# One change to a fused transformer kernel: the high-weight products of a half block before its low-weight products

## Chip, cores and metric

The kernel runs on one core of one Trainium2 chip. The metric is device time in microseconds of one execution, median of the runs; lower is better.

## What is computed

Two transformer blocks run over 256 tokens of width 2048, all in float32. The first block has two attention branches, a gated merge and then a mixture of 16,384 experts (PEER). The part that the change touches is the start of that mixture: the queries and the first expert table.

```
def peer_ffn(h, w_q, sub_keys, expert_u, expert_v):
    hf = h.reshape(t, d)
    q = (hf @ w_q).reshape(t, PEER_HEADS, 2, PEER_HALF)
...
        a = jax.nn.gelu(jnp.einsum('chkd,cd->chk', expert_u[ec], hc))
        w = (gc * a).astype(hc.dtype)
        return jnp.einsum('chk,chkd->cd', w, expert_v[ec])
```

## The kernel before

Every weight matrix is streamed through the core in blocks of 128 x 1024 floats, in one fixed order of 1,034 blocks (`STREAM`): projections, attention outputs, `w_qp` (expert queries, 32 blocks), `w_u` (first expert table, 256 blocks), `w_v` (second expert table, 256 blocks), then the second model part. Instead of gathering experts the kernel multiplies all of them and weights the results with routed gates.

To keep float32 accuracy with the one-pass `fp32r` products of TensorE, each operand is split into a high part (rounded) and a low part (the rest). SyncE loads a raw block into one of four slots. ScalarE copies it to `hi` (line 1065), VectorE subtracts to get `lo` (line 1504), each in two halves of 512 columns; `hi_ready` and `lo_ready` count the halves. There are two slots of `hi` and `lo`, so four half blocks. `block_used` is raised by the last product that reads a half block and lets ScalarE write that half again; SyncE reloads a raw slot when `lo_ready` says that it has been read.

In most stages the tokens are the stationary operand and the weights stream through, three products of 512 columns for each piece: high x high, low weights x high tokens, high weights x low tokens (lines 603 to 605, and 902 to 904 for `w_v`). In `w_qp` and `w_u` the roles are turned. The stationary operand is a 128 x 128 piece of the weights, and the tokens (`xt`: high and low part side by side, 256 + 256 columns) stream. Then the high weights take one product of 512 columns (line 832), whose two halves are high and low tokens, and the low weights one of 256 (line 833). Each half block has four such pieces, so eight products, and TensorE waits once, for the low part, ahead of them. For `w_qp` the four pieces go to four PSUM banks; for `w_u` all sixteen pieces of an expert tile add into one bank (6 or 7 by turns).

`w_u` has 128 tiles of 2 blocks: 86 are written out one by one, since VectorE does the routing (top-16 searches) beside them and GpSimd scatters the gates, and 42 run in a loop. ScalarE copies the right half of the tile's bank (`u_low`, line 1315), VectorE adds the left half and scales, ScalarE applies gelu. The order on each engine is fixed by program order. The sequence numbers of waits are constants in the written-out part and are worked out in registers in the loop.

Of the kernel before, what the change touches and what calls it, by code (L numbers as in the profile page):

```python
# [20 lines left out]
P = 128  # L21
T = 256
# [7 lines left out]
W = 512  # L30
# [51 lines left out]
QP_BANKS = [(0, 1, 6, 7), (2, 3, 4, 5)]  # L82
# [8 lines left out]
def qp_tile(k):  # L91

    return 2 * HOME_QP[k // 2] + k % 2
# [20 lines left out]
def build(nc, a, out, x2_dram, gates_dram):  # L114
    with ExitStack() as ctx:
# [3 lines left out]
        def sem(name):  # L119
            return ctx.enter_context(nc.semaphore(name))  # L120
# [6 lines left out]
        xt = xt_t[:, :].rearrange("p (k w t) -> p k w t", k=16, w=2)  # L127
        xt_hi, xt_lo = xt[:, :, 0], xt[:, :, 1]
# [138 lines left out]
        bank = [ctx.enter_context(nc.psum_tensor(f"bank{b}", [P, 512], F32)) for b in range(8)]  # L267
# [9 lines left out]
        hi_ready = sem("hi_ready")  # L277
        lo_ready = sem("lo_ready")
        block_used = sem("block_used")
# [282 lines left out]
        def _(pe):  # L562
# [253 lines left out]
            def beside_qp(slot):  # L816

                if slot in (13, 21, 29, 37):
                    qp_scores(slot // 8 - 1)
                if slot == 13:  # L820
                    pe.wait_ge(tm_ready, ready.next())
                    for t in range(2):
                        mm = pe.transpose(bank[7][:, t * P:t * P + P], REP[:, t], ident[:, :])
                    mm.then_inc(rstd_turned, 1)
# [1 line left out]
            first_h2 = turns.n - 6  # L826
            feed = late_feeder("h2", x2_there)

            def weights_by_tokens(acc, h_, l_, s, k, first, last):

                tile = qp_tile(k)
                pe.matmul(acc[:, :], h_[:, s], xt[:, tile].rearrange("p w t -> p (w t)"), start=first, stop=False)  # L832
                return pe.matmul(acc[:, 0:T], l_[:, s], xt_hi[:, tile], start=False, stop=last)  # L833

            for c in range(4):
                for q in range(8):
                    b = FIRST["w_qp"] + 8 * c + q
                    if c == 0:
                        feed(q)
                        pe.wait_ge(turn_out, first_h2 + q + 1)  # L840
                        if q == 0:
                            pe.wait_ge(chunk_out, FIRST_CHUNK["w_qp"] - 1)
                    if c == 1 and q == 0:
                        pe.wait_ge(chunk_out, FIRST_CHUNK["w_qp"])
                        pe.wait_ge(turn_out, turns.n)
                    if c >= 2 and q == 0:
                        pe.wait_ge(qpt_out, 4 * (c - 1))
                        pe.wait_ge(score_out, 2 * (c - 1))
                        pe.wait_ge(rstd_taken, 1)
                    h_, l_ = hi[b % 2], lo[b % 2]  # L850
                    for kk in range(2):
                        pe.wait_ge(lo_ready, 2 * b + kk + 1)
                        for n in range(4):
                            s = slice(kk * W + n * P, kk * W + n * P + P)
                            mm = weights_by_tokens(bank[QP_BANKS[c % 2][n]], h_, l_, s, 2 * q + kk, q == 0 and kk == 0,
                                                   q == 7 and kk == 1)
                        mm.then_inc(block_used, 1)
                    beside_qp(8 * c + q)

            def expert_u(j, i):  # L860
                g = FIRST_CHUNK["w_u"] + j
                if i is None and j < 2:
                    pe.wait_ge(qpt_out, 4 * 3)
                else:
                    pe.wait_ge(added, j - 1 if i is None else i * 2 + (j - 1))
                for q in range(2):
                    b = FIRST["w_u"] + 2 * j + q
                    h_, l_ = hi[b % 2], lo[b % 2]
                    for kk in range(8):
                        if kk % 4 == 0:  # L870
                            there = 2 * b + kk // 4 + 1
                            pe.wait_ge(lo_ready, there if i is None else i * 8 + there)
                        k = 8 * q + kk
                        s = slice(kk * P, kk * P + P)
                        mm = weights_by_tokens(bank[6 + g % 2], h_, l_, s, k, k == 0, k == 15)
                        if kk % 4 == 3:
                            mm.then_inc(block_used, 1)
                    if i is None:
                        beside_qp(32 + 2 * j + q)

            for j in range(ROUTE_TILES):
                expert_u(j, None)
            with pe.Fori(0, (N_EXPERT_TILES - ROUTE_TILES) // 2) as i:
                for j in range(2):
                    expert_u(ROUTE_TILES + j, i)
# [1638 lines left out]
```

## Time and profile before

| | |
|---|---|
| median of 3 runs | 3052.89 us (3052.17 to 3053.32) |
| profiled execution, its own time | 3050.78 us |
| its span in the profile | 3049.0 us |
| mean granted clock of TensorE | 0.999 |
| TensorE busy (products / loads of weights) | 3019.8 us (99%) / 2518.6 us (83%) |
| VectorE, ScalarE, GpSimd busy | 2104.6, 1603.7, 478.9 us |

PE is TensorE's product row, PEld its loads of weights, DVE VectorE, ACT ScalarE, POOL GpSimd, SP SyncE. Products are pipelined and their ends are modelled, so neighbouring products overlap in the records, and the distance from start to start says what one costs. The two lines of the change run from 681.7 us to 1503.1 us of the span.

### The profile page before, as it was taken

What the parts mean: (1) busy time and instruction counts of PE and PEld (TensorE: products, weight loads), DVE (VectorE), ACT (ScalarE), POOL (GpSimd) and SP (SyncE); (2) the same over time, 40 slices, a digit from 0 to 9 for tenths busy, and PEclk for the clock granted to TensorE, in tenths of its full rate; (3) what the DMA queues carried; (4) which work ended last, traced back from release to release, by engine and by line L of the source; (5) the groups of instructions that cost most, each with busy time, mean ns of one, the idle gap of its engine ahead of it and who ended that gap; (6) DMA issues with size and microseconds to landing.
All of it is one profiled execution on the core that took longest, in us unless ns stands there. A gap on an engine that the chain in (4) does not pass through costs nothing.

```text
span 3049.0 us, 45687 instructions
## 1 busy us (share of the span) xinstructions
PE 3019.8 (99%) x14774; PEld 2518.6 (83%) x14774; DVE 2104.6 (69%) x4141; ACT 1603.7 (53%) x2956; POOL 478.9 (16%) x335
## 2 busy tenths in 40 slices
PE   8999999999999999999999999999999999999999
PEld 7888887788888888888888888888878888887887
DVE  5568777766888888766666666666665776678865
ACT  5445564554555555555555555555564445556654
POOL 0000000000087777770000000000000000000000
PEclk9999999999999999999999999999999999999999
DMA  7877554566577777776666666666566556654355
GB/s 239 258 255 240 178 166 139 179 188 203 179 187 187 187 187 187 187 186 192 229 213 214 209 208 214 206 219 215 187 188 194 181 161 192 194 180 131 119 159 180
DMA packets 198303, 588.01 MB, mean 193 GB/s; under 512 B 54689, under 2 KB 55329, under 8 KB 197137
## 3 DMA queue, kind: packets, MB, share of 16 engines
q1 hardware_dynamic: 149920, 539.82, 56.8%
q0 software_dynamic: 47936, 46.06, 7.8%
q8 instruction: 80, 1.31, 0.2%
q14 instruction: 63, 0.51, 0.1%
q10 hardware_dynamic: 304, 0.30, 0.0%
HBM read 565.00 MB, written 21.10 MB: 192 GB/s over the span
## 4 chain that ended last, share of the span: by engine, by line
PE 94%; DVE 4%; DMA 1%; issue 1%; ACT 1%; SPq 0%; DVEq 0%; ACTq 0%
PE bank L832 18%; PE bank L603 13%; PE bank L605 13%; PE bank L604 13%; PE bank L833 9%; PE bank L902 8%; PE bank L903 8%; PE bank L904 8%; PE bank L573 1%; DVE lo L1504 1%; PE bank L668 1%; PE bank L680 0%; DVE nmax L1673 0%; DMA raw<-in_w_narrow 0%; DMA raw<-in_w_att 0%
## 5 line engine op out<-in xcount | busy, mean ns | idle before, releaser
L1065 ACT ACTIVATE hi<-raw 128x512 fp32r<-128x512 f32 (+1 forms) x2042 | 1284.6, 632 | 1347.9 <-PE bank L605 617.3
L1504 DVE TENSOR_TENSOR lo<-raw,hi 128x512 fp32r<-128x512 f32 (+1 forms) x2042 | 1388.6, 692 | 806.0 <-ACT hi L1065 772.0
L832 PE MATMUL bank<-xt,hi 128*128 128x512 f32 x2304 | 813.6, 398 | 0.1
L603 PE MATMUL bank<-hi,xt 128*128 128x512 f32 (+1 forms) x1924 | 767.9, 399 | 8.1 <-DVE lo L1504 7.9
L605 PE MATMUL bank<-hi,xt 128*128 128x512 f32 (+1 forms) x1924 | 750.0, 390 | 0.0
L604 PE MATMUL bank<-lo,xt 128*128 128x512 f32 (+1 forms) x1924 | 747.9, 389 | 0.0
L833 PE MATMUL bank<-xt,lo 128*128 128x256 f32 x2304 | 646.5, 281 | 0.0
L832 PEld LDWEIGHTS bank<-xt,hi 128*128 128x128 f32 x2304 | 432.8, 188 | 107.3 <-issue 0.4
L456 POOL DMA_INDIRECT gates_scratch<-picked,place x256 | 421.9, 1648 | 270.5 <-DVE picked L2034 164.6
L833 PEld LDWEIGHTS bank<-xt,lo 128*128 128x128 f32 x2304 | 435.1, 189 | 0.0
L603 PEld LDWEIGHTS bank<-hi,xt 128*128 128x128 f32 x1924 | 362.6, 188 | 83.6 <-issue 9.9
L605 PEld LDWEIGHTS bank<-hi,xt 128*128 128x128 f32 x1924 | 362.1, 188 | 77.0
L604 PEld LDWEIGHTS bank<-lo,xt 128*128 128x128 f32 x1924 | 363.0, 189 | 69.9
L902 PE MATMUL bank<-hi,w_hi 128*128 128x512 f32 x1024 | 406.0, 396 | 1.3 <-issue 1.3
L903 PE MATMUL bank<-lo,w_hi 128*128 128x512 f32 x1024 | 406.0, 396 | 0.0
L904 PE MATMUL bank<-hi,w_lo 128*128 128x512 f32 x1024 | 405.9, 396 | 0.0
L902 PEld LDWEIGHTS bank<-hi,w_hi 128*128 128x128 f32 x1024 | 192.9, 188 | 48.6 <-issue 1.6
L904 PEld LDWEIGHTS bank<-hi,w_lo 128*128 128x128 f32 x1024 | 192.9, 188 | 47.0
L903 PEld LDWEIGHTS bank<-lo,w_hi 128*128 128x128 f32 x1024 | 192.9, 188 | 47.0
L466 POOL DMA_DIRECT2D xt<-gates_scratch x31 | 23.3, 753 | 625.6 <-DVE hall L1714 504.1
L573 PE MATMUL bank<-ident,hall 128*128 128x128 f32 x398 | 61.3, 279 | 3.8 <-DVE xt L1571 2.6
L573 PEld LDWEIGHTS bank<-ident,hall 128*128 128x128 f32 x398 | 50.2, 144 | 15.7 <-issue 1.9
(224 smaller groups left out, 1552.4 us busy)
## 6 DMA issues: line engine op xcount, KB each, us to landing
raw<-in_w_u SPq DMA_DIRECT2D x256, 512.0 KB
raw<-in_w_v SPq DMA_DIRECT2D x256, 512.0 KB
raw<-in_w_ein SPq DMA_DIRECT2D x128, 512.0 KB
raw<-in_w_oin SPq DMA_DIRECT2D x72, 512.0 KB
raw<-in_w_att SPq DMA_DIRECT2D x64, 512.0 KB
raw<-in_w_gate SPq DMA_DIRECT2D x64, 512.0 KB
gates_scratch<-u_low POOLq DMA_DIRECT2D x16, 1024.0 KB, 7.4
raw<-in_w_out SPq DMA_DIRECT2D x32, 512.0 KB
```

The costliest lines, as they stand in the source:

```text
L456: gp.indirect_dma_start(cells, bass.IndirectOffsetOnAxis(ap=place[:, c:c + 1], axis=0), picked[:, c:c + 1], None, compute_op=ALU.add).then ...
L573: mm = pe.transpose(dst[:, k * T + t * P:k * T + t * P + P], tile[t], ident[:, :])
L603: pe.matmul(acc, xh, h_[:, s], start=first, stop=False)
L604: pe.matmul(acc, xh, l_[:, s], start=False, stop=False)
L605: mm = pe.matmul(acc, xl, h_[:, s], start=False, stop=last)
L832: pe.matmul(acc[:, :], h_[:, s], xt[:, tile].rearrange("p w t -> p (w t)"), start=first, stop=False)
L833: return pe.matmul(acc[:, 0:T], l_[:, s], xt_hi[:, tile], start=False, stop=last)
L902: pe.matmul(acc, wh, h_[:, s], start=first, stop=False)
L903: pe.matmul(acc, wh, l_[:, s], start=False, stop=False)
L904: mm = pe.matmul(acc, wl, h_[:, s], start=False, stop=last)
L1065: act.activation(hi[d][:, c], raw[s][:, c], ACT.Copy).then_inc(hi_ready, 2 // parts)
L1504: dve.tensor_tensor(lo[d][:, c], raw[s][:, c], hi[d][:, c].bitcast(F32), ALU.subtract)\
```

## The change

`weights_by_tokens` is divided into `high_by_tokens` and `low_by_tokens`. Per half block TensorE now waits for the high part, issues the four products of high weights (512 columns each), waits for the low part, and issues the four of low weights (256 columns each). The last low product still raises `block_used`. Nothing changes on the other engines.

```diff
-            def weights_by_tokens(acc, h_, l_, s, k, first, last):
-                tile = qp_tile(k)
-                pe.matmul(acc[:, :], h_[:, s], xt[:, tile].rearrange("p w t -> p (w t)"), start=first, stop=False)
-                return pe.matmul(acc[:, 0:T], l_[:, s], xt_hi[:, tile], start=False, stop=last)
+            def high_by_tokens(acc, h_, s, k, first):
+                pe.matmul(acc[:, :], h_[:, s], xt[:, qp_tile(k)].rearrange("p w t -> p (w t)"), start=first, stop=False)
+            def low_by_tokens(acc, l_, s, k, last):
+                return pe.matmul(acc[:, 0:T], l_[:, s], xt_hi[:, qp_tile(k)], start=False, stop=last)
...
                     for kk in range(2):
+                        parts = [slice(kk * W + n * P, kk * W + n * P + P) for n in range(4)]
+                        pe.wait_ge(hi_ready, 2 * b + kk + 1)
+                        for n in range(4):
+                            high_by_tokens(bank[QP_BANKS[c % 2][n]], h_, parts[n], 2 * q + kk, q == 0 and kk == 0)
                         pe.wait_ge(lo_ready, 2 * b + kk + 1)
                         for n in range(4):
-                            s = slice(kk * W + n * P, kk * W + n * P + P)
-                            mm = weights_by_tokens(bank[QP_BANKS[c % 2][n]], h_, l_, s, 2 * q + kk, q == 0 and kk == 0,
-                                                   q == 7 and kk == 1)
+                            mm = low_by_tokens(bank[QP_BANKS[c % 2][n]], l_, parts[n], 2 * q + kk, q == 7 and kk == 1)
                         mm.then_inc(block_used, 1)
...
-                    for kk in range(8):
-                        if kk % 4 == 0:
-                            there = 2 * b + kk // 4 + 1
-                            pe.wait_ge(lo_ready, there if i is None else i * 8 + there)
-                        k = 8 * q + kk
-                        s = slice(kk * P, kk * P + P)
-                        mm = weights_by_tokens(bank[6 + g % 2], h_, l_, s, k, k == 0, k == 15)
-                        if kk % 4 == 3:
-                            mm.then_inc(block_used, 1)
+                    for half in range(2):
+                        there = 2 * b + half + 1
+                        tiles = range(4 * half, 4 * half + 4)
+                        pe.wait_ge(hi_ready, there if i is None else i * 8 + there)
+                        for kk in tiles:
+                            high_by_tokens(bank[6 + g % 2], h_, slice(kk * P, kk * P + P), 8 * q + kk, 8 * q + kk == 0)
+                        pe.wait_ge(lo_ready, there if i is None else i * 8 + there)
+                        for kk in tiles:
+                            mm = low_by_tokens(bank[6 + g % 2], l_, slice(kk * P, kk * P + P), 8 * q + kk,
+                                               8 * q + kk == 15)
+                        mm.then_inc(block_used, 1)
```

## Rows read from the trace of the kernel before

**Rows 1.** Page: busy time of TensorE, and granted clock in 40 slices.
```profile
PE 3019.8 (99%) x14774; PEld 2518.6 (83%) x14774; DVE 2104.6 (69%) x4141; ACT 1603.7 (53%) x2956; POOL 478.9 (16%) x335
...
PEclk9999999999999999999999999999999999999999
```

**Rows 2.** Page: the chain that ended last, by engine and by line.
```profile
PE 94%; DVE 4%; DMA 1%; issue 1%; ACT 1%; SPq 0%; DVEq 0%; ACTq 0%
PE bank L832 18%; PE bank L603 13%; PE bank L605 13%; PE bank L604 13%; PE bank L833 9%; PE bank L902 8%; PE bank L903 8%; PE bank L904 8%; PE bank L573 1%; DVE lo L1504 1%; PE bank L668 1%; PE bank L680 0%; DVE nmax L1673 0%; DMA raw<-in_w_narrow 0%; DMA raw<-in_w_att 0%
```

**Rows 3.** Groups of lines, 681.6 to 1503.1 us; last column idle before, releaser.
```profile
L832 PE MATMUL bank<-xt,hi 128*128 128x512 f32 x2304 | 813.6, 398 | 0.1
L833 PE MATMUL bank<-xt,lo 128*128 128x256 f32 x2304 | 646.5, 281 | 0.0
...
L1504 DVE TENSOR_TENSOR lo<-raw,hi 128x512 fp32r<-128x512 f32 x576 | 393.3, 693 | 188.9 <-ACT hi L1065 166.3 <-issue 16.4 <-DVE hall L1945 0.6
L1065 ACT ACTIVATE hi<-raw 128x512 fp32r<-128x512 f32 x575 | 362.6, 632 | 363.0 <-PE bank L833 339.1 <-issue 20.5 <-DMA raw<-in_w_qp 2.7
```

**Rows 4.** Timeline, TensorE, one half block from the last product before: start, us, what.
```profile
1401.05 0.28 PE L833 MATMUL bank<-xt,lo 128*128 128x256 f32 x1
1401.16 0.40 PE L832 MATMUL bank<-xt,hi 128*128 128x512 f32 x1
1401.39 0.28 PE L833 MATMUL bank<-xt,lo 128*128 128x256 f32 x1
1401.51 0.40 PE L832 MATMUL bank<-xt,hi 128*128 128x512 f32 x1
1401.75 0.28 PE L833 MATMUL bank<-xt,lo 128*128 128x256 f32 x1
1401.87 0.40 PE L832 MATMUL bank<-xt,hi 128*128 128x512 f32 x1
1402.11 0.28 PE L833 MATMUL bank<-xt,lo 128*128 128x256 f32 x1
1402.22 0.40 PE L832 MATMUL bank<-xt,hi 128*128 128x512 f32 x1
1402.45 0.28 PE L833 MATMUL bank<-xt,lo 128*128 128x256 f32 x1
1402.57 0.40 PE L832 MATMUL bank<-xt,hi 128*128 128x512 f32 x1
```

**Rows 5.** Timeline, TensorE: first and last start of 16 pairs.
```profile
1100.12 0.40 PE L832 MATMUL bank<-xt,hi 128*128 128x512 f32 x1
...
1105.77 0.40 PE L832 MATMUL bank<-xt,hi 128*128 128x512 f32 x1
```

**Rows 6.** Timeline, all engines, the end of the stage before `w_v`.
```profile
1498.13 0.69 DVE L1504 TENSOR_TENSOR lo<-raw,hi 128x512 fp32r<-128x512 f32 x1 [0.73 <-ACT hi L1065]
...
1501.51 0.40 PE L832 MATMUL bank<-xt,hi 128*128 128x512 f32 x1
1501.51 0.19 PEld L833 LDWEIGHTS bank<-xt,lo 128*128 128x128 f32 x1
...
1502.81 0.28 PE L833 MATMUL bank<-xt,lo 128*128 128x256 f32 x1
...
1504.37 0.47 PE L902 MATMUL bank<-hi,w_hi 128*128 128x512 f32 x1 [1.29 <-issue]
```

**Rows 7.** Busy time in two stretches: from:to, length, PE, PEld, DVE, ACT, POOL, clock, DMA.
```profile
1600.00:2200.00 600.00, 600.00 (x2562) 482.36 (x2561) 367.26 (x642) 302.97 (x534) 17.39 (x24) 1.00 0.66 209
100.00:200.00 100.00, 100.00 (x443) 82.84 (x442) 56.90 (x84) 46.14 (x74) 6.69 (x6) 1.00 0.81 258
```

**Rows 8.** Timeline, TensorE, first projection: first of ten 320-column products, and what follows.
```profile
23.60 0.31 PE L605 MATMUL bank<-hi,xt 128*128 128x320 f32 x1
...
25.07 0.38 PE L573 MATMUL bank<-ident,hall 128*128 128x128 f32 x2
```

**Rows 9.** Timeline, TensorE: sixteen 128-column products of the key scores, and what follows.
```profile
722.10 1.95 PE L812 MATMUL bank<-hall 128*128 128x128 f32 x16
723.88 0.38 PE L823 MATMUL bank<-ident,hall 128*128 128x128 f32 x2
```

## Prediction

> **What bounds the kernel now.** I read the page first. TensorE is busy for 99% of the span at full granted clock [rows 1], and the chain that ended last runs through it for 94%, 27% of the span in the two lines that the change touches [rows 2]. So the question is what the 821 us stretch of those two lines does. In its groups of lines TensorE sat idle for 0.1 us ahead of 2,304 high products and 0.0 ahead of as many low ones [rows 3]: no product there ever waits for its weights. ScalarE and VectorE, which split the weights, are idle for 363 and 189 us of the same stretch, and almost all of it is put down to TensorE's line 833 and to each other. They are held back by TensorE, not the other way round. The busy times of the two product groups (813.6 and 646.5 us) add up to more than the stretch, since records of neighbouring products overlap; a mean of 398 or 281 ns is therefore no price. What a product costs is the distance from its start to the next start.
>
> These distances are in the timeline. From a high product (512 columns) to the low one behind it the half block of [rows 4] shows 0.23, 0.24, 0.24, 0.23 us, from a low one (256 columns) to the next high one 0.12, 0.12, 0.11, 0.12. Over sixteen pairs, from 1100.12 to 1105.77, it is 5.65 / 16 = 353 ns a pair [rows 5]. I take 235 for high-low and 118 for low-high. A half block is four pairs, 1.41 us, and 576 of them (64 of query weights, 512 of expert weights) make 813 us of the 821.
>
> **The waits.** Removed: 576 waits for the low part ahead of the whole half block. Added: 576 for the high part ahead of the high products, and the old wait moves between the fourth high and the first low product. The new wait can let TensorE start earlier only where it now stands waiting, and that is at most 0.1 us in all [rows 3]. The high part is no nearer to being late: in the last half block of the stretch the low part was written by 1498.13 + 0.69 = 1498.82, and its first high product starts at 1501.51, 2.7 us later [rows 6]. With half blocks of 1.41 us that is almost two of them in hand. Gain of the earlier start: 0 to 0.1 us.
>
> Cost of a wait that is already met: across the end of a half block the distance from the last low product at 1401.05 to the next high one at 1401.16 is 0.11 us, as at the places without a wait (0.11 to 0.12) [rows 4]. The timeline rounds to 10 ns, so the bound from above is 10 ns x 576 = 5.8 us; I take 0, because the 16-pair mean, with its four waits, is no longer than four pairs chosen inside one half block. In the looped part of the expert stage (42 of the 128 tiles) the new wait also needs a value worked out by TensorE's own queue; the same 2.7 us cover it. If that cover were gone, each wait would show in full, and the engine would have to fall behind by 2.7 us first. Behind the waiting instruction stand only the low products of the same half block, and then ScalarE, which waits for the last of them.
>
> **What is not moved in time.** The last product of a half block is a low one before and after, and the count that frees the half block is raised by it. ScalarE's split, VectorE's subtraction, SyncE's loads of raw blocks (released by the subtraction), ScalarE's copy of the low half of the accumulator and the chain over the 1.29 us gap before the value stage all hang on that same product [rows 6]. The high products of a tile now end about 4 x 118 = 470 ns before the last low one; nothing is released by that. So no transfer and no engine is moved, and the number of products, loads of weights and columns stays the same.
>
> **The order.** This is what remains: per half block four high-low and four low-high distances become three high-high, one high-low, three low-low and one low-high. The change is 3 x (HH + LL - 353) ns per half block, 1,728 times (HH + LL - 353) in all. Neither HH nor LL stands in this stage, so I bound them by the nearest rows.
>
> HH: in the long run of the value stage, products of 512 columns follow each other at 600 / 2562 = 234 ns, in the looped part of the input projection at 100 / 443 = 226 [rows 7]. So HH lies between 226 and the 235 that a high product takes now. I take 234, the stage with the same half blocks, splits and rates beside it.
>
> LL: no row has two products of 256 columns and one-pass operands in a row. The nearest are those of 320 columns in the first projection, ten of them from 23.60 to 25.07: 147 ns each [rows 8]. At the full granted clock of that stretch, 2.4 GHz, 64 columns fewer are 27 ns, so LL is 120. From below: sixteen 128-column products with a load each, from 722.10 to 723.88, take 111 ns apiece [rows 9], the shortest distance at which loads of full tiles were seen. From above: the value stage's 234 is 21 ns over the 213 that 512 columns take at 2.4 GHz; the same surplus on 107 ns for 256 columns gives 128.
>
> With 234 and 120 the pair is 354, one nanosecond over now: 1,728 x 1 ns = +1.7 us, and with a surplus that belongs to each product whatever its neighbour it is exactly 0. Corners: 226 + 111 = 337 gives -16 x 1.728 = -28 us, 235 + 128 = 363 gives +10 x 1.728 = +17 us.
>
> Is each low product's stream long enough to hide the next load? Now, too, four loads of a half block lie behind low products and four behind high ones, and that count stays. The run of four is new: 118 to 120 ns for one load and one product, with no long product between. The sixteen of [rows 9] show that such a couple can go in 111 ns, sixteen times in a row, so at 118 nothing should be short.
>
> The Trainium skill speaks against the change here: its page TensorE: Matmul & The Clock Gate, section Back-to-back issue gap, with the step-by-step part ahead of it, has the sequencer spend about 62 ns on each matmul when the hardware decoder is off, and lets that bind where the array's work is shorter. If a load costs as much, a low product takes 124 ns, and an estimate by that page is HH + LL = 358, +5 x 1.728 = +9 us; the 111 ns of [rows 9] speak against it.
>
> **The sum** is made against the profiled execution, 3050.8 us with a span of 3049.0; the median of the runs is 3052.9, 2.1 us more. Waits 0, order 0 to +1.7, earlier start -0.1: 3050.8 becomes 3051 to 3052.5, in medians 3053 to 3054.5. I predict 3053.5.
>
> **Rivals.**
> Faster: runs of equal products settle into the short rhythm of the input projection. HH 226 and LL 120 make 346, so -7 x 1.728 = -12 us, 3041. For it: every row of consecutive 512-column products is at or below today's 235, and the 226 of [rows 7] holds over 443 products. Against it: the value stage never reached that rhythm in 600 us.
> Slower: the low run is short of cover. Each load has only a low product's stream to hide behind, four times in a row, and LL grows to 128 with HH at 234: 362, +9 x 1.728 = +16 us, 3068. It decides from LL = 123 on (HH at 234). For it: no row shows such a run; against it, [rows 8, 9].
> Slower, another way: TensorE's own queue can't hand over a load and a product within a low product's stream. It needs the 2.7 us in hand to be used up as well [rows 6], which one low run of 470 ns can't do; if it did, LL would be the queue's time for two instructions, of which the rows give only that it is at most 111 ns [rows 9], so at worst the same bound of 128 and 3068. The page of the Trainium skill named above is what would put it at 124.
> The change does nothing that its wait is for: this is part of my forecast, since TensorE waits for no weights there.
>
> **How the numbers follow.** 0.2% is 6.1 us, about what a measurement of this kernel tells from no change; it is reached when HH + LL moves by only 3.5 ns, less than the 8 ns between the two stages of [rows 7]. That is why "same" does not get more. No change within 0.2%: 0.52. Faster (the short rhythm, and part of it): 0.27. Slower: 0.21, of it short cover 0.14, the queue 0.04 and waits near their 5.8 us bound 0.03. The likeliest case's own range is 3048 to 3058; the range for 8 in 10 reaches to both rivals, 3040 to 3068.
>
> **What would show it.** In the profile after: no new idle ahead of the high or low products; low products at 118 to 121 ns apart, high ones at 233 to 236, pair of one each near 354; the stretch of both lines 821 us long; the same 1.29 us gap before the value stage. It would be wrong if HH or LL moved by over 3 ns, or if a gap stood at the switch from high to low in each half block.

## The result, and the profile after

| | before | after |
|---|---|---|
| median of 20 runs each, the two kernels in alternation | 3052.97 us (3049.02 to 3053.97) | 3047.77 us (3044.37 to 3049.44) |
| ratio of the two, 95% interval | | 0.9986 [0.9979, 0.9992] |
| span of the profiled execution | 3049.0 us | 3046.1 us |
| first high to last low product | 681.7 to 1502.8: 821.1 us | 683.6 to 1499.9: 816.3 us |

The changed kernel is faster by 5.2 us, 0.14%, and the interval excludes 1. The forecast was no change, 3053.5 us. This comparison has the kernel before only at the slower of two levels that it turned out to have (3052 and 3038 us, see the experiments on its two rhythms); at the faster one it beats the changed kernel. The two profiled spans differ by only 2.9 us because the stretch begins 1.9 us later in the second one; ahead of it nothing was changed, and over all executions of this study its start varies between 681.4 and 685.9 us. The length of the stretch is the steadier measure.

The page of the changed kernel: busy times, clock, chain by engine. They answer to [rows 1, 2].
```profile
PE 3016.4 (99%) x14774; PEld 2521.5 (83%) x14774; DVE 2102.9 (69%) x4141; ACT 1603.6 (53%) x2956; POOL 490.2 (16%) x335
...
PEclk9999999999999999999999999999999999999999
...
PE 95%; DVE 4%; issue 1%; ACT 0%; DMA 0%; SPq 0%; DVEq 0%; ACTq 0%
```

Its groups of lines from 683.4 to 1500.3 us, which answer to [rows 3]; line 831 is now the high product, 835 the low one, 1071 ScalarE's split and 1510 VectorE's.
```profile
L831 PE MATMUL bank<-xt,hi 128*128 128x512 f32 x2304 | 629.2, 394 | 0.0
...
L1510 DVE TENSOR_TENSOR lo<-raw,hi 128x512 fp32r<-128x512 f32 x576 | 392.8, 692 | 185.9 <-ACT hi L1071 180.3 <-DVE hall L1951 0.4
L835 PE MATMUL bank<-xt,lo 128*128 128x256 f32 x2304 | 366.5, 281 | 0.0
L1071 ACT ACTIVATE hi<-raw 128x512 fp32r<-128x512 f32 x575 | 362.2, 632 | 358.0 <-PE bank L835 354.5 <-DMA raw<-in_w_qp 2.7 <-PE bank L605 0.7
```

No idle time ahead of the products, as before, and ScalarE and VectorE are held back as much as before. The busy time of the product groups has fallen (629.2 from 813.6, 366.5 from 646.5) with hardly any gain behind it: a group's busy time counts overlapping records of one line once, and in a run of four they overlap for longer. This is why the text ahead went by starts.

The first and last start in the view of each line (minimum, median and maximum of the modelled duration, then first and last start):
```profile
L831 PE MATMUL bank<-xt,hi x2304: 387/396/481, 683.6 to 1499.3; 128*128 128x512 f32 x192
```
```profile
L835 PE MATMUL bank<-xt,lo x2304: 274/281/285, 684.5 to 1499.9; 128*128 128x256 f32 x192
```

The timeline of TensorE, which answers to [rows 4, 5]. Four products of one line stand in one row; the start of the next row is what counts.
```profile
1100.05 1.09 PE L831 MATMUL bank<-xt,hi 128*128 128x512 f32 x4
1100.98 0.64 PE L835 MATMUL bank<-xt,lo 128*128 128x256 f32 x4
1101.46 1.09 PE L831 MATMUL bank<-xt,hi 128*128 128x512 f32 x4
...
1111.28 0.40 PE L831 MATMUL bank<-xt,hi 128*128 128x512 f32 x1
```

A high run of four lasts 0.93 us from its first start to the first low product, a low run 0.47 to 0.48. Eight half blocks, from 1100.05 to 1111.28, take 11.23 us, 1404 ns each. The prediction had 937 + 478 = 1415 ns for it (three times 234, 235, three times 120, 118), and the kernel before has 1412 to 1413. So 576 x (1404 - 1412) = -4.6 us, close to the -4.8 us of the stretch. Taken apart over 569 half blocks of the trace, the start distances by place in the half block are 234, 234, 232, 228 for the high and 118, 120, 119, 118 for the low products, against 236 and 117 by turns before.

The end of the stretch, which answers to [rows 6], has the same gap of 1.29 us:
```profile
1499.52 0.64 PE L835 MATMUL bank<-xt,lo 128*128 128x256 f32 x4
...
1501.45 0.47 PE L908 MATMUL bank<-hi,w_hi 128*128 128x512 f32 x1 [1.29 <-issue]
```

The value stage and the input projection, which answer to [rows 7], have the same rates (600 / 2563 = 234 ns, 100 / 443 = 226 ns):
```profile
1600.00:2200.00 600.00, 600.00 (x2563) 482.36 (x2562) 366.52 (x640) 302.98 (x534) 16.95 (x24) 1.00 0.66 209
100.00:200.00 100.00, 100.00 (x443) 82.81 (x442) 56.62 (x84) 46.30 (x74) 6.67 (x6) 1.00 0.80 256
```

### The profile page after: what moved, and what is told of

It reads as the page before. It is cut to its first block, busy times and chain, and to the rows that moved or that the text cites. A ratio compares the mean times of both kernels' runs of the same rounds, so it can differ in the third digit from the quotient of the medians.

```text
span 3046.1 us, 45687 instructions
## 1 busy us (share of the span) xinstructions
PE 3016.4 (99%) x14774; PEld 2521.5 (83%) x14774; DVE 2102.9 (69%) x4141; ACT 1603.6 (53%) x2956; POOL 490.2 (16%) x335
## 4 chain that ended last, share of the span: by engine, by line
PE 95%; DVE 4%; issue 1%; ACT 0%; DMA 0%; SPq 0%; DVEq 0%; ACTq 0%
PE bank L831 18%; PE bank L603 14%; PE bank L605 13%; PE bank L604 13%; PE bank L835 9%; PE bank L908 8%; PE bank L910 8%; PE bank L909 8%; PE bank L573 1%; DVE lo L1510 1%; PE bank L668 1%; PE bank L680 0%; DVE nmax L1679 0%; DMA raw<-in_w_narrow 0%; PE bank L690 0%
## 5 line engine op out<-in xcount | busy, mean ns | idle before, releaser
L831 PE MATMUL bank<-xt,hi 128*128 128x512 f32 x2304 | 629.2, 394 | 0.0
L456 POOL DMA_INDIRECT gates_scratch<-picked,place x256 | 433.3, 1692 | 266.4 <-DVE picked L2040 151.6
L831 PEld LDWEIGHTS bank<-xt,hi 128*128 128x128 f32 x2304 | 393.8, 189 | 52.8
L835 PEld LDWEIGHTS bank<-xt,lo 128*128 128x128 f32 x2304 | 353.5, 189 | 49.1
L835 PE MATMUL bank<-xt,lo 128*128 128x256 f32 x2304 | 366.5, 281 | 0.0
```

The source lines that it names most:

```text
L456: gp.indirect_dma_start(cells, bass.IndirectOffsetOnAxis(ap=place[:, c:c + 1], axis=0), picked[:, c:c + 1], None, compute_op=ALU.add).then ...
L831: pe.matmul(acc[:, :], h_[:, s], xt[:, qp_tile(k)].rearrange("p w t -> p (w t)"), start=first, stop=False)
L835: return pe.matmul(acc[:, 0:T], l_[:, s], xt_hi[:, qp_tile(k)], start=False, stop=last)
```

## Experiments: wait or order

**order_only.** Edit: the changed kernel's order with the old, single wait.

```diff
-                        pe.wait_ge(hi_ready, 2 * b + kk + 1)
+                        pe.wait_ge(lo_ready, 2 * b + kk + 1)
                         for n in range(4):
                             high_by_tokens(...)
-                        pe.wait_ge(lo_ready, 2 * b + kk + 1)
                         for n in range(4):
```
(and the same for `w_u`)

> Order of the changed kernel (four high, four low products per half block), with the single wait for the low part ahead of all eight, as before. Theory A, the order of stream lengths sets the distances and waits cost and give nothing: the stretch of the two product lines is 816.3 us long as in the changed kernel (821.1 before), the time 3048 us. Rival B, the gain comes from the early wait for the high part: 821 us, 3053 us.

Measured: 3047.5 us (12 runs, 3045.5 to 3049.4). Stretch 683.4 to 1500.0, 816.6 us:
```profile
L831 PE MATMUL bank<-xt,hi x2304: 387/396/481, 683.4 to 1499.4; 128*128 128x512 f32 x192
```
```profile
L835 PE MATMUL bank<-xt,lo x2304: 274/281/285, 684.4 to 1500.0; 128*128 128x256 f32 x192
```

**waits_only.** Edit: the kernel before with `pe.wait_ge(hi_ready, ...)` added ahead of `pe.wait_ge(lo_ready, ...)`, products by turns.

> Order of the kernel before (high and low product by turns), with a wait for the high part added ahead of the one for the low part in each half block. Theory A: stretch 821.1 us, 3053 us, so 576 more met waits cost under 0.5 us. Rival B: if the extra wait itself changes how TensorE's queue runs, the stretch comes near 816 us; if each costs 10 ns, 827 us.

Measured: 3052.1 us (12 runs; ten at 3048.9 to 3053.8, two at 3038.7 and 3039.2, on which below). Stretch 684.8 to 1505.9, 821.1 us:
```profile
L831 PE MATMUL bank<-xt,hi x2304: 389/398/478, 684.8 to 1505.7; 128*128 128x512 f32 x192
```
```profile
L835 PE MATMUL bank<-xt,lo x2304: 274/281/284, 685.0 to 1505.9; 128*128 128x256 f32 x192
```

Theory A holds and rival B falls, by the stretches: the order alone gives the whole gain, the waits neither give nor cost anything (the stretch has the 821.1 us of before with 576 waits more). The ratios of the total times to the kernel before are too wide to say it here, 0.9994 [0.9981, 1.0008] and 0.9998 [0.9983, 1.0012], since that kernel itself ran in two ways beside them.

## Experiments: what in the order

**pairs.** Edit: per half block, with one wait,

```python
for low, n in ((0, 0), (0, 1), (1, 0), (1, 1), (0, 2), (0, 3), (1, 2), (1, 3)):
```

> Two high, two low, two high, two low products per half block, one wait for the low part ahead. Theory A1, a price for each transition whatever came earlier (high-high 234 ns, high-low 228, low-low and low-high 118.5): a half block is 1398 ns, 5 to 6 less than in the changed kernel, the stretch 813 us, the time 3045 us. Theory A2, the distance falls only along a run of long products (234, 234, 232, 228 by position): two at a time stay at 234, a half block is 1410 ns, the stretch 820 us, the time 3052 us.

Measured: 3042.6 us (12 runs, 3040.4 to 3044.3), ratio to before 0.998 [0.9966, 0.9994]; stretch 682.1 to 1493.2, 811.1 us. Two high and two low products:
```profile
1399.92 0.63 PE L831 MATMUL bank<-xt,hi 128*128 128x512 f32 x2
1400.39 0.39 PE L835 MATMUL bank<-xt,lo 128*128 128x256 f32 x2
1400.62 0.62 PE L831 MATMUL bank<-xt,hi 128*128 128x512 f32 x2
1401.09 0.40 PE L835 MATMUL bank<-xt,lo 128*128 128x256 f32 x2
1401.32 0.63 PE L831 MATMUL bank<-xt,hi 128*128 128x512 f32 x2
```

From 1399.92 to 1401.32 it is 1.40 us for eight products. The 1398 ns of A1 was nearer than the 1410 of A2, but that was luck. By place in the run, over the whole stretch, the distances are 233 and 233 for the two high products and 115 and 116 for the two low ones, 1395 ns a half block. A1 had 228 for a high product ahead of a low one, and that did not come; the high ones stay near 234, as A2 said. What neither theory had is the low products behind a pair of high ones, 0.23 us for two.

**block8.** Edit: eight high products of a block, then its eight low ones.

> Eight high products and then eight low ones per whole block (waits: high part at each half, then low part at each half). Theory A1 (price per transition): 7 x 234 + 228 + 8 x 118.5 = 2814 ns a block, 1407 a half, 3 more than in the changed kernel: stretch 818 us, time 3050 us. Theory A2 (settling along a run): the last four high products go on at 227, so 2785 ns a block, 1392 a half: stretch 809 us, time 3041 us.

Measured: 3044.7 us (12 runs, 3041.7 to 3046.3), ratio 0.9989 [0.9974, 1.0003]; stretch 684.1 to 1496.8, 812.7 us:
```profile
1401.91 2.00 PE L831 MATMUL bank<-xt,hi 128*128 128x512 f32 x8
1403.76 1.11 PE L835 MATMUL bank<-xt,lo 128*128 128x256 f32 x8
1404.71 1.55 PE L831 MATMUL bank<-xt,hi 128*128 128x512 f32 x6
```

Eight high products take 1.85 us, eight low ones 0.95, so a half block 1.40 us (1397 ns by the distances that follow), between the 1407 of A1 and the 1392 of A2. By place in the run, counted over 281 blocks, the high distances are 233, 236, 228, 233, 231, 227, 227, 227 and the low ones 113, 119, then 120 to the end. So a fixed price for each transition (A1) falls: the high-high distance alone runs from 236 to 227. A2 has the direction right, a run of equal products settles, the long ones at 227 ns after five of them, the short ones at 120. But the way there is not a smooth fall, and the first low one behind long ones is cheaper than the settled price, so neither theory gives both pairs and block8.

**all512.** Edit: the kernel before, with the low product on all 512 columns; the product of low weights and low tokens, which the kernel before leaves out, is added to the result, so its total time says nothing.

```diff
-                return pe.matmul(acc[:, 0:T], l_[:, s], xt_hi[:, tile], start=False, stop=last)
+                return pe.matmul(acc[:, :], l_[:, s], xt[:, tile].rearrange("p w t -> p (w t)"), start=False, stop=last)
```

> Kernel before with its order (high and low product by turns, one wait), but the low product streams the tokens' high and low part too, 512 columns like the high one. This adds the low x low term, so TensorE does a third more work there; the time itself is not the point. Theory A, what costs the surplus is the change of stream length: all products settle at 227 ns, a half block is 1.81 us, the stretch 1053 us. Rival C, what costs is that the stationary operand comes from another tile (high, low, high, low) each time: distances stay at 234 to 236, the half block 1.87 to 1.89 us, the stretch 1085 to 1095 us.

Measured: 3284.2 us; stretch 683.5 to 1736.1, 1052.6 us. By turns, high and low tile, and still 0.227 us each (2.27 us for the ten from 1400.21 to 1402.48):
```profile
1400.21 0.39 PE L833 MATMUL bank<-xt,lo 128*128 128x512 f32 x1
1400.44 0.39 PE L832 MATMUL bank<-xt,hi 128*128 128x512 f32 x1
...
1402.48 0.39 PE L833 MATMUL bank<-xt,lo 128*128 128x512 f32 x1
```

The stretch is Theory A's to the microsecond, in one execution; rival C falls. Taking the stationary operand from another tile each time costs nothing. The surplus needs products of 512 and of 256 columns in one sequence, but the mixture alone does not set it: the next section has the same order without any surplus.

## Experiments: the kernel before has two rhythms

Beside the first four experiments the kernel before ran 35 times, and 9 of these runs lay at 3036 to 3042 us, the others at 3049 to 3056, none between.

**before_again1, before_again2.** The kernel before, unchanged.

> The kernel before once more. Of the 35 runs of it beside the first experiments 9 lay at 3036 to 3042 us, the others at 3049 to 3056. Theory A says the by-turns order can fall into a settled rhythm of 227 + 120 = 347 ns a pair, 2304 x 6.4 ns = 14.7 us less, 3038 us; if this execution is such a one, its stretch is 806 us and its pair 347, and everything outside is unchanged. Otherwise stretch 821.

> The kernel before once more, another execution, for the same question: pair 347 ns and stretch 806 us in an execution of about 3038 us, pair 353 and stretch 821 in one of about 3052.

Measured: 3037.7 and 3038.8 us; both caught the lower level. Sixteen pairs, as in [rows 5], now take 5.55 us, 347 ns a pair:
```profile
1100.22 0.39 PE L832 MATMUL bank<-xt,hi 128*128 128x512 f32 x1
...
1105.77 0.39 PE L832 MATMUL bank<-xt,hi 128*128 128x512 f32 x1
```

A stretch of the first of them (from:to, length, then busy time and records of each engine; a pair is twice the length over PE's records, up to 1 ns short, as products that reach over an edge are counted too):
```profile
1300.00:1480.00 180.00, 180.00 (x1040) 157.37 (x1039) 111.25 (x195) 101.01 (x195) 66.44 (x39) 1.00 0.74 192
```

The same stretch of the kernel before in the profile that the prediction read:
```profile
1300.00:1480.00 180.00, 180.00 (x1021) 156.03 (x1020) 110.66 (x192) 99.10 (x192) 60.23 (x38) 1.00 0.69 189
```

The one has 1040 records in 180 us, the other 1021. By starts a pair takes 346.7 and 353.3 ns, and each keeps its rhythm from 830 us to the end. The value stage is the same in both: from 1600 to 2200 us 2563 records there, 2562 in [rows 7].

Ahead of that the two traces agree, product by product, to a few ns, and they hold both rhythms: 353 ns a pair from 689 to 722 us, 347 from 724 to 770, 353 from 772 to 794, 347 from 797 to 824. The changes at 722, 770 and 794 us stand at groups of key scores between the products; the group at 746 us changes nothing. At 824 us there are no key scores. There TensorE halts for about a quarter of a microsecond, in the kernel before and in both of these executions, ahead of the first product of the ninth expert tile, and waits for nothing that the profile shows:
```profile
824.07 0.28 PE L833 MATMUL bank<-xt,lo 128*128 128x256 f32 x1
824.42 0.19 PEld L832 LDWEIGHTS bank<-xt,hi 128*128 128x128 f32 x1 [0.39 <-issue]
824.45 0.47 PE L832 MATMUL bank<-xt,hi 128*128 128x512 f32 x1
```

Behind this halt the executions part. The stretch is 681.4 to 1489.8, 808.4 us; the 806 expected counted on the gain over the whole stretch, and ahead of 824 us there is none.

So the by-turns order has no fixed price. Behind the halt it keeps 353 or 347 ns a pair over some 1,900 pairs. The halt is the last interruption ahead of them. Its own length does not tell the two apart: the distance over it is 610 ns in the kernel before and 609 and 608 in the two short ones. Over four sets of runs of the kernel before it was the shorter one in 0 of 20, 9 of 35, 6 of 11 and 1 of 11. The last three sets ran on three different chips, so the share may belong to the chip or to the moment; no run tells them apart. The changed order was never seen out of its band (32 runs with order_only, 3044.4 to 3049.4).

The orders side by side, 1300 to 1480 us of each: changed kernel (runs of four), pairs, runs of eight.
```profile
1300.00:1480.00 180.00, 180.00 (x1028) 157.28 (x1027) 110.58 (x194) 99.66 (x193) 67.14 (x39) 1.00 0.71 189
```
```profile
1300.00:1480.00 180.00, 180.00 (x1035) 157.04 (x1035) 111.24 (x195) 100.44 (x194) 67.85 (x39) 1.00 0.71 191
```
```profile
1300.00:1480.00 180.00, 180.00 (x1034) 158.47 (x1033) 107.40 (x193) 92.49 (x193) 56.89 (x37) 1.00 0.69 191
```

| order | pair, ns (by starts, 1300 to 1480 us) | surplus over 226.7 + 120.0 |
|---|---|---|
| by turns, long rhythm | 353.3 | 6.6 |
| runs of four (this change) | 350.8 | 4.1 |
| runs of eight | 348.6 | 1.9 |
| two and two | 348.2 | 1.5 |
| by turns, short rhythm | 346.7 | 0 |

Only the sum of the short rhythm is 227 + 120. Its single distances are 230 to 233 from high to low and 112 to 118 from low to high; those of the long one go round in threes, 232, 240, 236 and 118, 120, 114.

**kick_aligned.** Edit: by turns, but in the first block of expert tile 3 in runs of four; two small tiles moved as in the next section.

> By turns as in the kernel before, tiles moved, but in the first block of expert tile 3 (just behind the last key scores) four high and then four low products per half block. Theory E, the rhythm of the by-turns order is decided by the last disturbance ahead of the long undisturbed run: this one is different, so the share of 347 ns executions changes, to all or none of them if the new disturbance leaves no chance (3015 or 3030 us). Rival: the rhythm belongs to the chip or the moment: the same share as in the runs of turns_aligned beside it.

Measured: 3018.5 us (6 runs: four at 3016.0 to 3019.2, two at 3029.9). The profiled one had the short rhythm: 1041 records.
```profile
1300.00:1480.00 180.00, 180.00 (x1041) 158.72 (x1040) 111.12 (x195) 101.09 (x195) 67.47 (x40) 1.00 0.73 192
```

By the totals neither all nor none; 4 of 6 against 2 of 6 in turns_aligned beside it can't be told apart. But the edit acts at 797 us, ahead of the halt, so it was not the last disturbance. What it did stands right behind it. These are 48 pairs of the kernel before (16.64 us, 347 ns each) and 48 of this run (16.96 us, 353 ns each):
```profile
800.61 0.39 PE L832 MATMUL bank<-xt,hi 128*128 128x512 f32 x1
...
817.25 0.39 PE L832 MATMUL bank<-xt,hi 128*128 128x512 f32 x1
```
```profile
800.85 0.40 PE L831 MATMUL bank<-xt,hi 128*128 128x512 f32 x1
...
817.81 0.40 PE L831 MATMUL bank<-xt,hi 128*128 128x512 f32 x1
```

So a changed disturbance did change the rhythm, up to the next one: at the halt this execution went from 353 to 347 ns. Theory E holds for that piece. What makes TensorE halt there, and what draws the rhythm behind it, stays open.

## Experiments: why the value stage has 234 ns

The prediction took its high-high distance from the value stage. The stationary tiles of that stage, `w_hi` and `w_lo`, lie behind a tile of 16 and one of 2 floats, so they start 96 bytes past a multiple of 128 in each partition; `xt`, `hi` and `lo` start at a multiple of 128. These places are worked out from the order of the tiles in the program, with the 2 floats counted as 32 bytes (by their size alone it would be 72 bytes past); the traces hold no addresses.

**pairs_aligned.** Edit, on top of pairs:

```diff
-        iota16 = sb("iota16", 16)
...
-        token = sb("token", 2)
...
         w_lo = [sb(f"w_lo{s}", T, F32R) for s in range(2)]
+        iota16 = sb("iota16", 16)
+        token = sb("token", 2)
```

> The order of the run called pairs, and two small tiles (16 and 2 floats) allocated after the stationary tiles of the value stage, so that these start at a multiple of 128 bytes per partition instead of 96 bytes past one. It tests why 512-column products take 234 ns in the value stage and 227 in the projections, from which the prediction's high-high distance was taken. Theory D, the odd start address: the value stage's products go to 227 ns, 3072 x 7.6 ns = 23 us less, 3019 us. Rival: the distance is a rhythm that depends on what came before, not on the address: value stage unchanged at 234, total 3042.6 us as for pairs.

Measured: 3019.5 us (6 runs, 3018.4 to 3021.3), ratio to before 0.9913 [0.9888, 0.9937]. The value stage has 600 / 2647 = 227 ns a product:
```profile
1600.00:2200.00 600.00, 598.50 (x2647) 495.41 (x2646) 379.63 (x663) 312.26 (x552) 17.65 (x25) 1.00 0.69 215
```

**turns_aligned** (the kernel before with this move alone) and **after_aligned** (the changed kernel with it).

> The kernel before with nothing changed but the place of the two small tiles, so that the value stage's stationary tiles start at a multiple of 128 bytes. Theory D (address) holds for the value stage whatever the order ahead of it: 23 us less than whichever rhythm the by-turns stage falls into, 3030 us with 353 ns a pair or 3015 us with 347. If the address helped only together with the pairs order, it would stay at 3038 or 3053 us.

> The changed kernel with the two small tiles moved. Theory: the order of this change has one rhythm only (1403 ns a half block), so 3047.8 - 23 = 3025 us, all runs within some 5 us. Against the by-turns order it is then 5 us better in that one's slow rhythm and 10 us worse in its fast one.

Measured: turns_aligned four runs at 3029.1 to 3032.2, two at 3016.5 and 3017.6; after_aligned 3025.9 us (5 runs, 3024.0 to 3026.2). Ratios to before 0.9912 [0.9892, 0.9932] and 0.9914 [0.9899, 0.9928]. Value stages of the two:
```profile
1600.00:2200.00 600.00, 600.00 (x2649) 496.97 (x2648) 378.81 (x661) 312.62 (x551) 17.32 (x24) 1.00 0.69 216
```
```profile
1600.00:2200.00 600.00, 600.00 (x2651) 496.78 (x2650) 379.21 (x661) 311.45 (x549) 16.85 (x24) 1.00 0.69 215
```

**pairs_at64.** Only the tile of 2 floats moved; start 64 bytes past a multiple of 128.

> As pairs_aligned, but only the tile of 2 floats is moved, so that the value stage's stationary tiles start 64 bytes past a multiple of 128 (96 past one in the kernel before, 0 past one in pairs_aligned). If 64 is enough the value stage has products every 227 ns and the time is 3020 us; if it takes 128, products every 234 ns and 3043 us.

Measured: 3039.8 us (one run), value stage 600 / 2573 = 233 ns:
```profile
1600.00:2200.00 600.00, 600.00 (x2573) 480.89 (x2572) 367.89 (x643) 304.13 (x536) 16.58 (x23) 1.00 0.66 209
```

So the place of the tiles costs 22 to 23 us in each of the three orders, and half way is not enough: 64 past the multiple gives 233 ns, 96 past it 234, and only 0 past it 227. The move also shifts some tiles that no product of that stage reads. Whether it is the load of the stationary tile that suffers, or something else that hangs on its start address, was not tested.

## Where the prediction failed

**The step that failed** is the sum of the order, "1,728 times (HH + LL - 353)". It left the one high-low and the one low-high distance of a half block at today's 235 and 118 and put HH at 234 and LL at 120: +1.7 us. Measured are 929 ns for the high run (predicted 937) and 474 for the low run (478). HH was right in number (233.6), but by luck: it was taken from the value stage, whose 234 comes from the place of its stationary tiles, while here 234 is only where a run of high products begins, and after five it is 227 (block8). LL is 118.6, predicted 120. The largest miss is the high product just ahead of the low run, 228 and not 235: a distance depends on the products before it as well as on the next. The term is 576 x (1404 - 1412) = -4.6 us instead of +1.7, a difference of 6.3 us; the forecast missed the median by 5.7. The 3047.8 us lie inside the range of 3040 to 3068 and within the 0.2% called no change, but just below the 3048 to 3058 given for that case. The sign named for being wrong, HH or LL off by over 3 ns, did not come: the error sat in the high-low distance that the sum had left as it was.

**What lay under it**: the 353 ns were taken as the price of a pair. They are one of two rhythms of the same code, and the trace that the prediction read already held both: 347 ns a pair from 724 to 770 and from 797 to 824 us. The faster rival of the prediction, that equal products settle to about 227 and 120, is what block8 shows within a run of eight; the argument against it, that the value stage never reached 227 in 600 us, fell with the start address. The changed order goes part of the way only. Against the short rhythm of the kernel before (3038 us) the change is a loss of some 10 us; with the tiles moved it is 3025.9 us (after_aligned) against 3016.5 and 3017.6 (turns_aligned).

**What held.** Waits: predicted 0, measured 0 either way (waits_only, order_only). No gain from starting on the high part early, since nothing stood waiting [rows 3]. Nothing else moved: no idle ahead of the products, the same 1.29 us gap, the same rates outside. LL stayed inside its bounds of 111 and 128, and the 120 derived from [rows 8] is exact for a settled run (block8). The queue hands over low products at 118 ns, so the 124 ns of the rival with the sequencer didn't show.

**The size of "same".** 0.2% was taken as what a measurement tells. With 20 runs each the interval was 0.07% to either side, and the stretch in the trace told the two orders apart by 4.8 us at once.

The Trainium skill, TensorE: Matmul & The Clock Gate (Back-to-back issue gap), has columns over 2.4 GHz plus about 2.5 ns as the gap of single warm products. For 512 columns that is an estimate of 216 ns. These one-pass float32 products settle at 227, so the measurement decides: 13 ns over the 213 that the columns take, and about the same with 320 and 256 columns (147 in [rows 8], 120 in block8).

## What to carry to other kernels

Where TensorE never waits, an order of products with different column counts is worth a few ns a product; measure the start distances of each order in the trace rather than add up prices from other stages. Look at the start address of every stationary tile: here two small tiles in front cost 0.75%. Look for places where the rhythm of equal work changes within one trace; here a look at 700 to 830 us would have shown both before anything was changed. And run an unchanged kernel often enough to see whether it has two levels, before a few microseconds are credited to an edit; the best steady version found is pairs_aligned, 3019.5 us, 33 us below the slower level of before, of which the order is 10 and the address 23.

## What the runs showed of the hardware that was not expected

- Uninterrupted by-turns products of 512 and 256 columns hold one of two rhythms, 353 or 347 ns a pair, at the same granted clock of 1.00. An interruption by other products or by a halt can switch between them, several times within one execution; behind the halt at 824 us it differs from one execution to the next.
- Equal products settle: at 227 ns for 512 columns after about five, at 120 for 256. The first short product behind long ones takes 113.
- 512-column products with a stationary tile that starts 96 or 64 bytes past a multiple of 128 (worked out from the program) hold 234 or 233 ns; in the kernel before they never settle in 600 us.
